# ScalarE casts for the scan levels, two signed exponentials, GpSimd scaling of the memory tokens, and an earlier start of stick-breaking attention

### Which function is being tuned?

```python
def first_block(...):                        # DEPTH = 2
    for l in range(DEPTH):
        h = rmsnorm(x, norm_pre[l])
        (hq, hf_f, hf_b, hi, hz, ca, cb, cz, sb, sc, sv, sz,
         aq, ak, av, az, mq, mz) = split_cols(h @ w_in[l])
        y_hg = hgrn2_branch(hq, hf_f, hf_b, hi, hz, ...)   # gated linear scan, both directions
        ...
        mem_kv = rmsnorm(mem, mem_norm[l]) @ w_mem_kv[l]
        ...
# gla_scan: a = cumsum(log f); scores[t, s] = sum_k q[t,k] k[s,k] exp(a[t,k] - a[s,k]), s <= t
# stick-breaking attention, 16 heads, over q k^T: for each key the log of its own
# sigmoid plus the running sum of -softplus over the keys between it and the query
```

### What was edited?

- ten projections of the levels (`LEVEL_CAST`) have their chunk's high part made by ACT, in a place between ACT's copies, instead of by DVE;
- the absolute value over the whole tile and one exponential become two exponentials over half of the tile each, with scale -1 where the difference is positive and scale +1 where it is negative;
- the memory tokens `memT` are scaled into `MT` by GpSimd, for the first block after their copy out of PSUM, which ACT now does in level 1; for the second block at the first block's branches;
- at the start DVE computes the first three steps on the bound logits ahead of the split of the first chunk, and the second split ahead of the wait for their exponential;
- in the stick-breaking layer the scores of heads 0 to 3 are computed between the two parts of the last value projection, ACT loads the exponential table before it copies values, and copies the second half of the values after head 3.

Renamed and added semaphores and the list `level_split` are left out.

```diff
...
         PRE = ("cb", "ca", "cz")
         FILL = (("sc", "sv"), ("sb",), ("sz", "mq"), ("mk",), ("mv", "mz"), ("aq",), ("ak",), ("az",),
                 ("hz",))
+        LEVEL_CAST = ("sc", "sv", "sb", "sz", "mq", "mz", "aq", "ak", "az", "hz")
         COL = dict(hq=0, hf=1, hb=2, hi=3, hz=4, ca=5, cb=6, cz=7, sb=8, sc=9, sv=10, sz=11, aq=12, az=14, mq=15,
                    mz=16)
         GATE_SEQ = [(n, j) for n in ORDER for j in range(NCH)]
...
                         if mid is not None:
                             mid()
 
-            def keys_values(key_k, key_v, parts):
-
-                w_h, w_l = (a.rearrange("p (k n) -> p k n", k=KT) for a in next_split(eng, parts, key_v))
+            def keys_values(key_k, key_v, parts, scalar=False):
+
+                w_h, w_l = (a.rearrange("p (k n) -> p k n", k=KT) for a in next_split(eng, parts, key_v, scalar=scalar))
                 ps = open_bank(eng, key_k)
                 for k in range(KT):
                     for i, (w, h) in enumerate(((w_h, hH), (w_h, hL), (w_l, hH))):
...
 
                     w_in, w_kv, c0 = io["w_in"][l], io["w_mem_kv"][l], AKV * W
                     if key == "mk":
-                        eng.wait_ge(memL_ready, nth(pe, memL_ready))
+                        eng.wait_ge(mem_scaled, (l + 1) * KT)
                         memory_columns((key, l), [rows8(w_kv, 0, W)], False)
                     elif key == "mv":
                         memory_columns((key, l), [rows8(w_kv, W, W)], True)
                     elif key == "ak":
-                        keys_values(("ak", l), ("av", l), [rows8(w_in, c0, W)])
+                        keys_values(("ak", l), ("av", l), [rows8(w_in, c0, W)], scalar=True)
                     else:
-                        columns((key, l), [rows8(w_in, COL[key] * W, W)], key == "hi", arrivals=arrivals)
+                        columns((key, l), [rows8(w_in, COL[key] * W, W)], key == "hi", arrivals=arrivals, scalar=key in LEVEL_CAST)
+                    if key in LEVEL_CAST:
+                        level_split[key, l] = len(splits) - 1
 
                 def gate(g):
                     n, j = GATE_SEQ[g]
...
                 if c == 0:
                     split_no["sq", 0, 0] = len(splits) - 1
                 columns(("sk", c), [rows8(w_sb, D + c * CW, CW)])
-            for c in range(2):
-                wide("sv2", 0, c, w_sb, 2 * D)
+            def first_scores():
+
+                for h in (0, 2):
+                    sb_qk(h)
 
             def sb_qk(h):
                 ct = h // 2
...
                                   sbw[(h + a) % 8][:, s * S:S + s * P], start=s == 0, stop=s == T - 1)
                 last.then_inc(*fills(key))
 
+            for c in range(2):
+                wide("sv2", 0, c, w_sb, 2 * D, mid=first_scores if c else None)
             for i in range(0, SB_H + 4, 2):
-                if i < SB_H:
+                if 4 <= i < SB_H:
                     sb_qk(i)
                 if 2 <= i < SB_H + 2:
                     sb_cum(i - 2)
...
             eng.dma_start(sinkb[:, :], io["attn_sink"].rearrange("l h -> (l h)").partition_broadcast(P))\
                 .then_inc(sink_loaded, 16)
 
+            def scale_memory(l):
+
+                for k in range(KT):
+                    g.tensor_scalar(MT[:, k, :], memT[:, k, :], pcol(("nmem", l), k % CT, k // CT), None, ALU.mult)\
+                        .then_inc(mem_scaled, 1)
+                    eng.wait_ge(mem_scaled, own(mem_scaled))
+
+            for j in range(KT // 2):
+                eng.wait_ge(*emptied_at(("memT", j)))
+            scale_memory(0)
             for h in range(AT_HEADS):
                 eng.wait_ge(*emptied_at(("rel", h)))
             eng.dma_start(rel_d.ap().rearrange("h p n -> p h n"), relwide).then_inc(rel_stored, 16)
...
                     eng.dma_start(wb_slots[slot].rearrange("p (k n) -> p k n", k=CT),
                                   io["w_branch"][l, n].rearrange("(k p) n -> p k n", p=P))\
                         .then_inc(branch_loaded[slot], 16)
+                if l == 0:
+                    eng.wait_ge(merged, NCH)
+                    scale_memory(1)
             if stop == "block1":
                 return
             eng.wait_ge(x_ready, nth(po, x_ready))
...
 
             load_table(LN_EXP)
             eng.wait_ge(consts_made, nth(ac, consts_made))
+            scrap_x = L[:, :, :, :].rearrange("p a t n -> p (a t n)").unsqueeze(1).to_broadcast([P, T, D])
             tiles = lambda a: a.rearrange("p (t a) s -> p t (a s)", t=T)
             for l in range(DEPTH):
                 def x_arrives(t):
...
                     else:
                         eng.wait_ge((x_half, x_ready)[t], nth(ac, (x_half, x_ready)[t]))
 
-                rms_stats(X, tiles(MT[:, :, :]), D, rstd_ready, arrives=x_arrives)
+                rms_stats(X, (tiles(MT[:, :, :]), scrap_x)[l], D, rstd_ready, arrives=x_arrives)
                 if l == 0:
                     eng.wait_ge(*filled_at("params"))
                     ps = banks[items["params"][0]]
...
                         dst = dict(sc=sct, sb=sbb, mq=mq, mk=mk, mv=flat3(MV[:, :, :]), aq=aq)[key]
                         copy_out((key, l), dst, scale=HD ** -0.5 if key in ("mq", "aq") else 1.0)
 
+                def level_high(key):
+
+                    n = level_split[key, l]
+                    eng.wait_ge(*landed_at(splits[n]))
+                    eng.wait_ge(*done_at(split_prev[n]))
+                    act(split_tiles(split_slot[n])[0], ring[:, splits[n] % RING, :], ACT.Copy).then_inc(act_high, 1)
+                    eng.wait_ge(act_high, own(act_high))
+
+                cast_behind = dict(sc="sb", sv="sz", sb="mq", sz="mz", mz="ak", aq="az", ak="hz")
+                cast_behind["mk"] = "aq"
+
                 def gate(g):
                     n = l * len(GATE_SEQ) + g
                     if n >= GSLOTS:
...
                 for i in range(len(LEVELS)):
                     if LEVELS[i]:
                         eng.wait_ge(level_diff, nth(ac, level_diff))
-                        act(E2[:, :, :], E2[:, :, :], ACT.Abs).then_inc(se_done, 1)
-                        eng.wait_ge(se_done, own(se_done))
-                        act(E2[:, :, :], E2[:, :, :], ACT.Exp, scale=-1.0).then_inc(level_exp, 1)
+                        sides = E2[:, :, :].rearrange("p a (b n) -> p (a b) n", n=2 * LEVELS[i])
+                        act(sides[:, :, 0:LEVELS[i]], sides[:, :, 0:LEVELS[i]], ACT.Exp, scale=-1.0)
+                        act(sides[:, :, LEVELS[i]:], sides[:, :, LEVELS[i]:], ACT.Exp).then_inc(level_exp, 1)
                         eng.wait_ge(level_exp, own(level_exp))
                     if i == 0:
                         copy_out(("hi", l), HV[:, :, :].rearrange("p t n -> p (t n)"))
-                        for key in PRE:
+                        for key, cast in zip(PRE, (None, "sc", None)):
                             projected(key)
-                        if l == 0:
-                            for i in range(KT // 2):
-                                eng.wait_ge(*filled_at(("memT", i)))
-                            for i in range(KT // 2):
-                                copy_out(("memT", i), memT[:, 2 * i:2 * i + 2, :].rearrange("p k s -> p (k s)"))
-                                eng.wait_ge(*emptied_at(("memT", i)))
-                        for k in range(KT):
-                            ins = act(MT[:, k, :], memT[:, k, :], ACT.Copy, scale=pcol(("nmem", l), k % CT, k // CT))
-                        ins.then_inc(memL_ready, 1)
-                        eng.wait_ge(memL_ready, own(memL_ready))
+                            if cast:
+                                level_high(cast)
+                        level_high("sv")
                     else:
                         for key in FILL[i - 1]:
                             projected(key)
+                            if key in cast_behind:
+                                level_high(cast_behind[key])
+                        if (l, i) == (0, 1):
+                            for j in range(KT // 2):
+                                copy_out(("memT", j), memT[:, 2 * j:2 * j + 2, :].rearrange("p k s -> p (k s)"))
                 for key in FILL[len(LEVELS) - 1]:
                     projected(key)
 
...
             for c in range(NCH):
                 copy_out(("sq", c), SQT[:, c * 512:(c + 1) * 512], scale=HD ** -0.5)
                 copy_out(("sk", c), SKT[:, c * 512:(c + 1) * 512])
-            for c in range(2):
+            load_table(LN_EXP)
+
+            def values(c):
+
                 for t in range(T):
                     copy_out(("sv2", 0, c, t), SV_[:, t, c * 512:(c + 1) * 512])
-            load_table(LN_EXP)
+
+            values(0)
             for i in range(SB_H + 3):
                 if 3 <= i:
                     eng.wait_ge(*emptied_at(("sc2", i - 3)))
...
                     eng.wait_ge(se_done, own(se_done))
```

(24 more changed lines are left out.)

### What did one profiled run look like?

How to read it: one execution, slowest core, us unless ns; L and a number is a source line. 1 busy time by engine, 2 the same in 40 slices (tenths; PEclk the granted TensorE clock), 3 DMA queues, 4 the chain that set the end, 5 groups by cost and what they waited for, 6 DMA issues and landing times.

```text
span 1471.2 us, 22888 instructions
## 1 busy us (share of the span) xinstructions
PE 1382.8 (94%) x9268; PEld 1237.0 (84%) x9268; DVE 1121.5 (76%) x1468; ACT 587.0 (40%) x866; POOL 23.3 (2%) x50
## 2 busy tenths in 40 slices
PE   6989999998999999999999999999989969999997
PEld 6989888997998988997997678888779757888876
DVE  6798698667998898667777886778776668767776
ACT  3522332335233232333213634655630462545564
POOL 1000100000000000001000000000000000000000
PEclk9999999999999999999997999999999989999999
DMA  7535644544544534544552044688855404367883
GB/s 251 173 90 168 233 154 144 172 143 129 172 144 143 201 126 136 196 144 120 164 173 86 9 164 143 216 284 277 298 173 183 143 0 151 121 215 261 289 280 114
DMA packets 195000, 249.67 MB, mean 170 GB/s; under 512 B 5786, under 2 KB 168858, under 8 KB 194896
## 3 DMA queue, kind: packets, MB, share of 16 engines
q1 hardware_dynamic: 189136, 227.66, 47.5%
q0 software_dynamic: 5072, 18.73, 3.6%
q10 hardware_dynamic: 688, 1.82, 0.3%
HBM read 246.09 MB, written 2.10 MB: 169 GB/s over the span
## 4 chain that ended last, share of the span: by engine, by line
PE 62%; DVE 26%; ACT 5%; DMA 5%; issue 2%; SPq 0%; POOL 0%; DVEq 0%; ACTq 0%; POOLq 0%
PE bank L452 29%; DVE wL L1800 8%; PE bank L476 8%; PE bank L677 4%; PE bank L1048 4%; DVE wH L1798 3%; PE bank L991 3%; ACT wH L1659 2%; DMA ring<-in_moe_w_down 2%; DVE proj L1970 1%; DMA ring<-in_moe_w_gate 1%; DVE work L1989 1%; PE bank L1029 1%; PE bank L511 1%; PE bank L792 1%
## 5 line engine op out<-in xcount | busy, mean ns | idle before, releaser
L1800 DVE TENSOR_TENSOR wL<-ring,wH 128x2048 fp32r<-128x2048 f32 x182 | 415.2, 2281 | 85.3 <-ACT wH L1659 71.4
L452 PE MATMUL bank<-hH,wH 128*128 128x256 f32 x1584 | 461.4, 291 | 13.3 <-DVE wL L1800 13.2
L452 PE MATMUL bank<-hL,wH 128*128 128x256 f32 x1584 | 450.4, 284 | 0.0
L452 PE MATMUL bank<-hH,wL 128*128 128x256 f32 x1584 | 450.1, 284 | 0.0
L452 PEld LDWEIGHTS bank<-hH,wH 128*128 128x128 f32 x1584 | 306.0, 193 | 24.2 <-DVE wL L1800 19.0
L452 PEld LDWEIGHTS bank<-hL,wH 128*128 128x128 f32 x1584 | 306.2, 193 | 0.8
L452 PEld LDWEIGHTS bank<-hH,wL 128*128 128x128 f32 x1584 | 306.0, 193 | 0.0
L1659 ACT ACTIVATE wH<-ring 128x2048 fp32r<-128x2048 f32 x65 | 124.7, 1919 | 68.4 <-PE bank L1048 15.8
L1798 DVE CAST wH<-ring 128x2048 fp32r<-128x2048 f32 x91 | 110.6, 1216 | 35.8 <-PE bank L452 16.2
L1397 ACT ACTIVATE big<-bank 128x512 f32<-128x512 f32 x40 | 23.9, 598 | 151.1 <-PE bank L452 151.0
L1800 DVE TENSOR_TENSOR XHL<-ring,XHL 128x2048 fp32r<-128x2048 f32 x28 | 64.1, 2290 | 13.1 <-ACT XHL L1659 12.8
(11 more groups left out here) (447 smaller groups left out, 2340.0 us busy)
## 6 DMA issues: line engine op xcount, KB each, us to landing
ring<-in_w_gate SPq DMA_DIRECT2D x40, 1024.0 KB, 5.2
ring<-in_w_in SPq DMA_DIRECT2D x34, 1024.0 KB, 5.5
ring<-in_moe_w_down SPq DMA_DIRECT2D x32, 1024.0 KB, 5.0
ring<-in_moe_w_gate SPq DMA_DIRECT2D x40, 512.0 KB, 4.0
ring<-in_moe_w_up SPq DMA_DIRECT2D x40, 512.0 KB, 5.0
ring<-in_moe_w_gate SPq DMA_DIRECT2D x12, 1024.0 KB, 5.3
ring<-in_moe_w_up SPq DMA_DIRECT2D x12, 1024.0 KB, 5.8
ring<-in_sb_w_in SPq DMA_DIRECT2D x12, 1024.0 KB, 5.0
```

The costliest lines, as they stand in the source:

```text
L452: last = mm(ps[:, m * CW:m * CW + (width if token_major else S)], a, b, start=k == 0 and i == 0, stop=k == KT - 1 and i == 2)
L1800: tt(low, raw_w, high, ALU.subtract).then_inc(split_ready, 1)
```

### What were the times without the change?

| | |
|---|---|
| time, median of 3 runs | 1470.09 us (1469.85 to 1471.21) |
| the profiled execution's own time | 1473.4 us |
| its span in the trace | 1471.2 us |
| PE busy | 1382.8 us, 94% |
| DVE busy | 1121.5 us, 76% |
| ACT busy | 587.0 us, 40% |
| GpSimd (POOL) busy | 23.3 us, 2% |
| chain that ended last | PE 62%, DVE 26%, ACT 5%, DMA 5% |

### What was expected?

PE was taken as the limit in the scan levels, with DVE close behind. Gains of 4 + 2 + 2 + 4 = 12 us, less 2 us for new waits, gave 1460 us, 8 times in 10 between 1453 and 1468 us.

### Did it help?

New time over old: 0.9877, so faster.

| | before | after |
|---|---|---|
| time, median of 4 runs | 1470.65 us (1469.85 to 1473.68) | 1453.07 us (1452.08 to 1454.43) |
| the profiled execution's own time, and its span | 1473.4, 1471.2 us | 1453.3, 1451.5 us |
| PE / DVE / ACT / GpSimd busy | 1382.8 / 1121.5 / 587.0 / 23.3 us | 1377.8 / 1097.6 / 601.6 / 41.7 us |

The ratio is 0.9877 with a 95% interval of 0.986 to 0.9894: 17.6 us less by the medians, where 10 were forecast.

What follows compares the result with a forecast made beforehand.

Steps and rivals of the forecast that it cites:

- held by a cycle through three engines: Stick-breaking heads' later part: said to be held by this cycle, which with the second half's copies leaves 4 us.
- the head start: Stick-breaking layer: heads begin under the value projection, 5.45 us, and table load of 1.28 us leaves the chain; 4 us counted.
- PE is the limit in the levels: Scan levels: ten casts leaving DVE give back at most PE's idle 7.1 and 3.7 us; estimated 4 and 2 us.
- DVE's splits ended most of PE's waits: Scan levels: DVE is close behind PE, with 104.4 and 108.6 us busy, and its splits end most of PE's short waits.
- start and levels together: First block: 4 us back in its levels, and about 2 us of the first 30 us from the earlier second split.
- 2 us for new waits: Whole kernel: 2 us taken off the 12 us sum of gains for new waits; no place named.
- The rival: Levels: ACT, blocked on a cast's slot, delivers exponentials 1 us late in 16 levels, about 1480 us; chance of slower 0.08.

### Why the prediction had the direction and little more than half of the size

- **The main cause was missed.** Of 17.6 us, about 9 came from two lines at the end of the diff. They let DVE empty the PSUM banks of the stick-breaking outputs (the product of weights and values of two heads, `so`) one turn of its loop earlier. Put alone into the kernel before, they took it from 1472.3 to 1463.08 us, and cut PE's waits for these banks from 9.8 to 1.3 us. The changed kernel with only these lines put back had a ratio of 0.9941 where the changed kernel has 0.9877. The prediction had no term for them.
- **The step that failed** was that the heads' later part is "held by a cycle through three engines", so that only 4 us could be won in this layer. The cycle was no fixed latency. Four times in it PE stood for a bank, 2.3 to 2.8 us each. The waits of the kernel before showed it as PE's running sum waiting for hL, the low part of an output that DVE makes as it empties the bank, and which this matmul doesn't read. Without these waits ACT is close to the limit: in the kernel before with only the two lines changed it is busy for 36.3 of 40.0 us of heads, 2.3 us a head. The stretch from the value projection to the output projection fell from 72.60 us to 63.35 us with the two lines alone and to 61.50 us with the whole change.
- **The term that stood for this stretch, the head start, was too large.** It was counted as 6.7 us less 2.7. With the early emptying in place it is worth 1.9 us by one pair of traces (63.35 against 61.50 us). With the late emptying it is worth nothing (1463.2 us with it, 1463.95 us without). ACT does begin its heads under the projection. It then idles 3.0 us, as DVE splits a chunk ahead of the first running sum's result, and copies the held-back values for 1.1 us.
- **That PE is the limit in the levels, and that its idle time bounds the gain, was right.** The stretch of the second block's projections and levels fell by 3.7 us (131.5 to 127.8), nearly all of PE's idle 3.7 us in its levels, where 2 were forecast. With the casts back on DVE it was 131.6 us: the casts were all of it. Two exponentials by sign and the scaling on GpSimd gave nothing measurable there. But it is not so that DVE's splits ended most of PE's waits, as the prediction read it: in the second block 3.3 of 3.6 us were waits for the scaled keys and queries of a level, in the first 3.6 of 7.1. DVE casting less made those come in time.
- **The first block gave less than forecast, and by another route.** For start and levels together 6 us were forecast. The stretch from the first projection `hf` to the scan's output took 139.6 and 141.2 us in two traces of the old code and 136.5 to 137.6 us in three of the new, about 3 us less. The start did its part: PE's wait ahead of the second projection, for its chunk's low part, 2.2 and 1.0 us in the two traces of the old code, is gone. But the ten casts gave nothing here: with them back on DVE the stretch was 135.7 us in one trace, shorter than with them on ACT. What gained beside the start was that PE's wait of 2.0 us for a low part went, which in the kernel before followed on ACT's scaling of the memory tokens ahead of an exponential.
- **The "2 us for new waits" existed**: it was one wait of 3.3 us in the first block. The transposed memory tokens now keep four of eight banks until ACT reaches their copies behind three casts, and the next level's matmuls need one of them. With the copies moved ahead this stretch took 132.3 us and the kernel 1448.79 us, ratio 0.9826.
- **The rival**, exponentials late in every level, didn't come. With ACT waiting for slots, PE still waited for DVE for only 0.3 us in the second block's levels.
- **Clock.** With the waits the granted clock changed: over value projection and heads it was 0.91 before and 1.00 after, 0.97 in the kernel before with only the early emptying, and 0.90 and 0.95 in the two changed kernels with the late one. (1.00 - 0.91) x 2 x 72.6 is about 13 us at the lower of the two levels, 1.2 GHz, that no longer occur, and PE's busy time for the same matmuls fell by 5.2 us. This is part of the 11 us and wasn't in the forecast.

The Trainium skill, "Trainium Kernel Development and Optimization", Best Practices, says that consistent bubbles can mean that SBUF or PSUM ran out. The trace agrees: four recurring waits of 2.3 to 2.8 us on the same matmul line were the sign.

What stays open: how the 11.1 us split between waits and clock, since no run changed one without the other, and how the first block's gain splits between the start, the scaling that left ACT and the shorter exponentials, since no run changed one of these alone.

### What carries over to other kernels?

When PE waits for a tile that its instruction doesn't read, look for the buffer it writes: with banks handed out in turn, whoever empties the bank eight openings back can set the pace, and its place in the other engine's program is a term of its own. In a diff, price a moved evacuation as carefully as a moved computation; here one such move took 9 us off the kernel's time, and another put 4 to 5 us on one stretch of it. Compare traces between the same instructions, and against a second trace of unchanged code, before a difference of 1 to 3 us is put down to the change.

### What did the runs show of the hardware?

- The granted clock of the same code differs between executions. Over 150 to 170 us the kernel before had 0.83; the kernel before with only the emptying of the stick-breaking outputs moved, the same code up to there, had 1.00:

```profile
150.00:170.00 20.00, 20.00 (x120) 16.20 (x120) 12.29 (x16) 5.09 (x11) 3.55 (x6) 0.83 0.49 165
150.00:170.00 20.00, 20.00 (x145) 16.80 (x144) 13.41 (x17) 6.71 (x16) 4.22 (x6) 1.00 0.55 188
```

  In 20 us in which PE was never idle 120 matmuls started against 145; the work is shifted by about 1.4 us between the two, so part of the difference is in which matmuls they are.
- While GpSimd scaled the memory tokens (8.48 us for eight tiles), two of four DVE products in the same level took longer than the other two. DVE's timeline of the changed kernel:

```profile
78.85 0.43 DVE L2035 TENSOR_TENSOR work<-proj,work 128x256 f32<-128x256 f32 x1 [0.68 <-ACT work L1436]
79.31 0.58 DVE L2037 TENSOR_TENSOR work<-proj,work 128x256 f32<-128x256 f32 x1
79.93 0.42 DVE L2039 TENSOR_TENSOR work<-proj,work 128x256 f32<-128x256 f32 x1
80.39 0.58 DVE L2041 TENSOR_TENSOR work<-proj,work 128x256 f32<-128x256 f32 x1
```

  In the second block, where GpSimd was idle, all four took 0.42 to 0.43 us. The Trainium skill, "GPSIMD Engine Reference", Key points, says that GpSimd shares its SBUF interfaces with VectorE and contends with DVE instructions of two SBUF inputs. The trace agrees for half of these, by 0.15 us each, too little to count here.
